# Moving the last three modulation chunks of a two-layer diffusion step from attention to the end of the first mixture of experts

### What does this kernel compute?

```python
for layer in range(2):                       # layer 0: attention, layer 1: SSD (Mamba-2)
    sh1, sc1, g1, sh2, sc2, g2 = split(silu(cond) @ mod_w[layer] + mod_b[layer], 6)   # cond: c or c_ctx
    h = rms_norm(x, norm1_g[layer]) * (1 + sc1) + sh1
    x = x + g1 * mixer(h)
    h = rms_norm(x, norm2_g[layer]) * (1 + sc2) + sh2
    x = x + g2 * moe(h)                      # 16 experts in 4 groups, top 2 of the top group
```

### What does the change do?

Chunks 21, 22 and 23 leave steps 34, 36 and 38 of attention. They become a batch of their own, multiplied after the last surplus pack and before `combine`, in the place of nothing else: the matmuls without use stay. Their weights go to three pages of the experts' ring (at 18, 22 and 5), requested when the last ring pack is done and as the first surplus pack of the last trip has been multiplied (gate and up; down). The rows of the layer-1 modulation are turned and stored then, too, and `MS` and `COND` move to pages that stay untouched until there.

```diff
--- before.py
+++ after.py
@@ -116,8 +116,8 @@
         bias_cols = COLS0[:, 2 * KD:2 * KD + 4 * MB_ROWS]
         g1_cols = COLS0[:, 2 * KD + 4 * MB_ROWS:].rearrange("p (l k) -> p l k", l=2)
         MODC = page(49.25, 8 * MB_ROWS).rearrange("p (c b) -> p c b", c=2)
-        MS = page(22.5, 256)
-        COND = page(22, KD * 64).rearrange("p (k c) -> p k c", c=64)
+        MS = page(52, 256)
+        COND = page(52.5, KD * 64).rearrange("p (k c) -> p k c", c=64)
         MROW = page(49.5, 2 * P, 3 * MB_ROWS).rearrange("b (c n) -> b c n", c=2)
 
         EX = [page(at, 4 * PG).rearrange("p (k n) -> p k n", k=KD) for at in (28, 23)]
@@ -184,16 +184,19 @@
                 return []
             return ([4] if k == 3 else []) if q < 2 else ([0, 1], [2], [3], [4])[k]
 
+        GAP = 21
+        GAPW = [page(at, 4 * PG).rearrange("p (k n) -> p k n", k=KD) for at in (18, 22, 5)]
+
         def mod_number(s):
-            return 6 + (s - 4) // 2 if s % 2 == 0 and 4 <= s < PAIRS else None
+            return 6 + (s - 4) // 2 if s % 2 == 0 and 4 <= s <= 2 * (GAP - 6) + 2 else None
 
         def sums_taken(n):
             return 0 if n < 1 else 1 if n < 3 else 2 if n < 7 else n - 4
 
-        BATCHES = [(0, 2), (2, 4), (4, 12), (12, 24)]
+        BATCHES = [(0, 2), (2, 4), (4, 12), (12, GAP), (GAP, 24)]
         CHUNK_AT = (0, 2, 1, 3)
         SPANS = ((0, 0, P), (1, P, 2 * P), (1, 2 * P, TOK))
-        TURN_AFTER = {2 * (n1 - 6) + 3: b for b, (n0, n1) in enumerate(BATCHES) if n0 >= 4}
+        TURN_AFTER = {2 * (n1 - 6) + 3: b for b, (n0, n1) in enumerate(BATCHES) if 4 <= n0 < GAP}
 
 
         RW = sb("RW", [P, KD + 1, NE])
@@ -466,7 +469,7 @@
             xs_c = xs_d[1:1 + ROWS].rearrange("(a p) n -> a (p n)", p=P).rearrange("a (q c m) -> a q c m", c=5, m=256)
             ys_c = ys_d[1:1 + ROWS].rearrange("(a p) n -> a (p n)", p=P).rearrange("a (q c m) -> a q c m", c=4, m=256)
             sp.wait_ge(s_zero, 2)
-            for r0, rounds, l, b0 in ((0, 3, 0, 6), (3, 6, 1, 0)):
+            for r0, rounds, l, b0 in ((0, 3, 0, 6), (3, 4, 1, 0)):
                 with sp.Fori(0, rounds) as i:
                     for m, j in enumerate((0, 2)):
                         sp.wait_ge(s_wused[j], i + (r0 + 1))
@@ -479,7 +482,12 @@
                             sp.dma_start(ys_c[i * 2 + (12 + m)], zeros.unsqueeze(1).to_broadcast([P, 4, 256])).then_inc(s_rows, 16)
                 if l == 0:
                     load_wo(1)
-            sp.wait_ge(s_wused[0], 10)
+            sp.wait_ge(s_wused[0], 8)
+            sp.dma_start(WS[0], wv[1][8]).then_inc(s_w[0], 16)
+            for piece in range(20, 24):
+                sp.dma_start(xs_c[piece], zeros[0:104].unsqueeze(1).to_broadcast([104, 5, 256])).then_inc(s_rows, 16)
+                sp.dma_start(ys_c[piece], zeros.unsqueeze(1).to_broadcast([P, 4, 256])).then_inc(s_rows, 16)
+            sp.wait_ge(s_wused[0], 9)
             load_wo(0)
 
 
@@ -505,7 +513,7 @@
                     sp.dma_start(WD[m], dv[e]).then_inc(pk["ldn"][m], 16)
 
                 if l == 0:
-                    sp.wait_ge(s_wused[2], 10)
+                    sp.wait_ge(s_wused[2], 8)
                     load_in(0, 0)
                     sp.wait_ge(s_oev, HALVES)
                     load_in(1, 1)
@@ -573,6 +581,12 @@
 
 
             ipv = in_proj[0].rearrange("(k p) n -> p k n", p=P)
+            sp.wait_ge(PK["gu"], PACKS)
+            sp.dma_start(GAPW[0], wv[1][9]).then_inc(s_ex[0], 16)
+            sp.wait_ge(PK["gu"], trips_of(sp, 0) * 2 + (PACKS - 1))
+            sp.dma_start(GAPW[1], wv[1][10]).then_inc(s_ex[1], 16)
+            sp.wait_ge(PK["dn"], trips_of(sp, 0) * 2 + (PACKS - 1))
+            sp.dma_start(GAPW[2], wv[1][11]).then_inc(s_ex[0], 16)
             sp.wait_ge(PK["gu"], trips_of(sp, 0) * 2 + PACKS)
             sp.dma_start(CWR[0:5, :], conv_w[0]).then_inc(s_ssdin, 16)
             sp.dma_start(CWR[5:6, :], conv_b).then_inc(s_ssdin, 16)
@@ -737,7 +751,7 @@
                 b = next(b for b, (n0, n1) in enumerate(BATCHES) if n0 <= n < n1)
                 n0, n1 = BATCHES[b]
                 at, c0 = 30 - 2 * (n - n0), 0 if bank == 7 else 2 * P
-                first, final = (n0, n1 - 1) if b < 2 else (4, 7) if n < 8 else (n, n)
+                first, final = (n0, n1 - 1) if b in (0, 1, 4) else (4, 7) if n < 8 else (n, n)
                 if n == first:
                     pe.wait_ge(s_mcols, b)
                     pe.wait_ge(s_ms, sums_taken(n - 1))
@@ -751,7 +765,7 @@
 
             def mod_turn(b, bank):
 
-                pe.wait_ge(s_ms, sums_taken(BATCHES[b][1] - 1))
+                pe.wait_ge(s_ms, sums_taken(BATCHES[b][1] - 1) if b < 4 else sums_taken(GAP - 1) + 1)
                 w = 2 * (BATCHES[b][1] - BATCHES[b][0])
                 for m in range(4):
                     for r in range(2):
@@ -952,7 +966,7 @@
                     pe.wait_ge(s_rs, 3)
                     mod_rows(0, 2, 7)
 
-            pe.wait_ge(s_w[0], 16 * 15)
+            pe.wait_ge(s_w[0], 16 * 14)
             pe.wait_ge(s_w[1], 16 * 6)
             pe.wait_ge(s_ptd, len(by_dve))
             pe.wait_ge(s_pta, len(by_act))
@@ -960,8 +974,6 @@
                 pe.wait_ge(s_oev, 2 * t + 2)
                 if t == 1:
                     pe.wait_ge(s_oev, HALVES)
-                    pe.wait_ge(s_mcols, 4)
-                    mod_rows(2, 4, 3)
                 if t >= 2:
                     pe.wait_ge(s_opm, t - 1)
                 for j in range(2):
@@ -1085,6 +1097,10 @@
 
             moe(0)
 
+            pe.wait_ge(PK["ycopy"], trips_of(pe, 0) * 2 + PACKS)
+            for n, (ex, count) in zip(range(GAP, 24), ((0, 5), (1, 4), (0, 5))):
+                pe.wait_ge(s_ex[ex], 16 * count)
+                mod_chunk(GAPW[n - GAP], n, 5, s_exused[ex])
             pe.wait_ge(s_ssdin, 112)
             for a in range(24):
                 last = nc.tensor.transpose(ps[:, 7, a * 6:(a + 1) * 6], CWR[0:6, a * P:(a + 1) * P], ident[0:6, 0:6])
@@ -1099,12 +1115,17 @@
                 if t == NT - 1:
                     last.then_inc(s_pre_pe, 1)
 
-            fill(6, 7, 320, 192)
+            mod_turn(4, 5)
+            fill(6, 3, 320, 192)
+            pe.wait_ge(s_mcols, 5)
+            mod_rows(2, 4, 5)
             pe.wait_ge(ES["gat"][0], 32)
             fill(6, 19, 320, 192)
             for t in range(NT):
                 if t >= 1:
                     fill(6, 9 if t == 1 else 2, 320, 192)
+                if t == 1:
+                    pe.wait_ge(s_mrow, 2)
                 norm_transpose(2, t)
                 if t >= 1:
                     step_product(t - 1)
@@ -1330,7 +1351,7 @@
                 if b == 0 and n == 1:
                     pe.wait_ge(s_y, SG * 5 + 1)
                 if t == 0:
-                    sem, count = ((s_wbc, 32 * SG + 16), (s_w[0], 16 * 16), (s_w[2], 16 * 12), (s_w[1], 16 * 7))[2 * a + b]
+                    sem, count = ((s_wbc, 32 * SG + 16), (s_w[0], 16 * 15), (s_w[2], 16 * 10), (s_w[1], 16 * 7))[2 * a + b]
                     pe.wait_ge(sem, count)
                 w = WO[a][b]
                 for k in range(KD):
@@ -1507,9 +1528,6 @@
                         act.wait_ge(s_x1, l * (NT + 1) + t + 1)
                         order(nc.scalar.activation(SQX, X[:, t, :], ACT.Square, accum_out=ssq[:, t:t + 1]))
                         nc.scalar.activation(ssq[:, t:t + 1], ssq[:, t:t + 1], ACT.Sqrt, scale=1.0 / D, bias=eps[:, :]).then_inc(s_sd, 1)
-                    if l == 0 and t == 0:
-                        act.wait_ge(s_modst[0], 16)
-                        mod_rows_out(2, 4, 2, 3)
 
             def moe(l):
                 second_norm(l)
@@ -1599,6 +1617,8 @@
                     last.then_inc(s_hT, 1)
 
                 if l == 0:
+                    act.wait_ge(s_modst[0], 16)
+                    mod_rows_out(2, 4, 2, 5)
                     act.wait_ge(s_mc, 3)
                 for t in range(NT + (2 if l == 0 else 0)):
                     if l == 0 and 1 <= t <= NT:
@@ -1662,6 +1682,7 @@
             conv_in(0)
             conv_in(1)
             act.wait_ge(s_pre_pe, 3)
+            act.wait_ge(s_modst[1], 16)
             for i, dst in enumerate((CUM, EA, sp0, CD)):
                 nc.scalar.activation(dst, ps[:, (4, 4, 5, 7)[i], 0:320].rearrange("p (t d h) -> p t d h", t=NT, d=2),
                                      ACT.Copy if i == 0 else ACT.Exp).then_inc(s_pre_act, 1)
@@ -2184,6 +2205,11 @@
                                                 AB[:, 1, 1, cc, k:k + 1], ALU.mult, ALU.add)
                     last.then_inc(s_apd, 1)
 
+                if l == 0:
+                    dve.wait_ge(s_exused[0], 5)
+                    dve.wait_ge(s_exused[1], 4)
+                    V_.tensor_copy(MS, ps[:, 5, 2 * P:4 * P]).then_inc(s_ms, 1)
+                    mod_columns(4, 5)
                 for t in range(NT + (2 if l == 0 else 0)):
                     if t < NT:
                         combine(t)
@@ -2300,6 +2326,7 @@
```

(3 more changed lines are left out.)

### What does the profiler show before the change?

How to read it: one execution, slowest core, us unless ns; L and a number is a source line. 1 busy time by engine, 2 the same in 40 slices (tenths; PEclk the granted TensorE clock), 3 DMA queues, 4 the chain that set the end, 5 groups by cost and what they waited for, 6 DMA issues and landing times.

```text
span 1528.4 us, 19704 instructions
## 1 busy us (share of the span) xinstructions
PE 1446.7 (95%) x7585; PEld 773.9 (51%) x7585; DVE 744.4 (49%) x1267; ACT 513.1 (34%) x1205; POOL 176.8 (12%) x177
## 2 busy tenths in 40 slices
PE   6999899999989999999999999999999999899992
PEld 4444544444455333386557567567565445633331
DVE  1143566563453343258667667676662033533333
ACT  4112445542121111154483483573660011111111
POOL 0121100000002000020230320410410100200002
PEclk9999999999999999989999999999999999999996
DMA  9601999886058999782343143243174112899995
GB/s 345 250 1 54 344 314 355 270 281 224 8 200 342 407 418 404 310 302 65 119 138 105 61 138 110 69 124 111 41 273 182 58 67 83 351 405 419 407 404 220
DMA packets 129985, 335.47 MB, mean 219 GB/s; under 512 B 8711, under 2 KB 44448, under 8 KB 119648
## 3 DMA queue, kind: packets, MB, share of 16 engines
q1 hardware_dynamic: 109046, 272.11, 48.8%
q0 software_dynamic: 8496, 31.33, 5.5%
q10 hardware_dynamic: 12352, 30.79, 5.1%
HBM read 281.92 MB, written 52.27 MB: 219 GB/s over the span
## 4 chain that ended last, share of the span: by engine, by line
PE 83%; DVE 5%; DMA 4%; ACT 3%; issue 2%; POOL 2%; SPq 1%; POOLq 0%; ACTq 0%; DVEq 0%
PE ps L1021 13%; PE ps L1170 11%; PE ps L1337 9%; PE ps L1226 9%; PE ps L802 7%; PE ps L1042 7%; PE ps L969 5%; PE ps L747 2%; PE ps L1316 2%; DMA mem<-in_mod_w 2%; PE ps L893 2%; PE ps L877 2%; PE ps L1308 2%; PE ps L1005 2%; PE ps L995 1%
## 5 line engine op out<-in xcount | busy, mean ns | idle before, releaser
L1021 PE MATMUL ps<-mem 128*32 128x512 f32 (+1 forms) x1408 | 198.1, 594 | 2.1 <-ACT mem L1526 2.1
L1170 PE MATMUL ps<-mem 128*128 128x320 f32 x616 | 169.9, 433 | 0.6 <-ACT mem L1672 0.6
L1226 PE MATMUL ps<-mem 128*128 128x512 f32 x320 | 144.6, 592 | 0.0
L1337 PE MATMUL ps<-mem 128*128 128x512 f32 x320 | 139.0, 593 | 0.4 <-DVE mem L2314 0.4
L1170 PEld LDWEIGHTS ps<-mem 128*128 128x128 f32 x616 | 115.3, 190 | 46.2 <-ACT mem L1672 0.9
L1021 PEld LDWEIGHTS ps<-mem 128*32 128x32 f32 (+1 forms) x1408 | 59.0, 117 | 123.3 <-issue 123.1
L802 PE MATMUL ps<-mem 128*128 128x512 f32 x240 | 106.6, 601 | 0.6 <-DVE mem L1853 0.6
L1042 PE MATMUL ps<-mem 128*32 128x512 f32 (+1 forms) x704 | 101.9, 595 | 2.9 <-ACT mem L1540 2.9
L1337 PEld LDWEIGHTS ps<-mem 128*128 128x128 f32 x320 | 60.2, 190 | 73.8 <-issue 73.1
L1687 ACT ACTIVATE mem<-mem,small 128x128 f32<-128x128 f32 x320 | 95.1, 390 | 5.5 <-DMA mem<-cum_rows 5.5
L1226 PEld LDWEIGHTS ps<-mem 128*128 128x128 f32 x320 | 59.3, 190 | 65.7 <-issue 65.0
(11 more groups left out here) (359 smaller groups left out, 2048.4 us busy)
## 6 DMA issues: line engine op xcount, KB each, us to landing
mem<-in_mod_w SPq DMA_DIRECT2D x24, 2048.0 KB, 13.0
mem<-in_expert_w_gate SPq DMA_DIRECT2D x40, 1024.0 KB, 10.3
mem<-in_expert_w_up SPq DMA_DIRECT2D x40, 1024.0 KB, 13.5
mem<-in_expert_w_down SPq DMA_DIRECT2D x40, 1024.0 KB, 15.4
mem<-cum_rows SPq DMA_DIRECT2D x40, 512.0 KB, 4.8
slot_results<-mem ACTq DMA_DIRECT2D x28, 512.0 KB, 7.9
mem<-slot_rows ACTq DMA_DIRECT2D x26, 520.0 KB, 9.9
slot_rows<-mem SPq DMA_DIRECT2D x24, 520.0 KB
```

Of the source, the lines that this page charges most:

```text
L1021: last = nc.tensor.matmul(ps[c:c + w, 2 + j, :], XGT[j][:, k, c:c + w], GUW[l][m][:, :, k, :], start=(k == 0), stop=(k == KD - 1))
L1170: last = nc.tensor.matmul(ps[:, bank, 0:HALF], w[:, k, :], x[:, k, :], start=(k == 0), stop=(k == HK - 1))
L1226: last = nc.tensor.matmul(ps[:, ZBANK[t], :], HT[:, k, t * P:(t + 1) * P], WZ[2 * k // KD][:, k % (KD // 2), :], start=(k == 0), stop=(k = ...
L1337: last = nc.tensor.matmul(ps[:, 4 + (n + 1) % 4, :], YT[b][:, k, t * P:(t + 1) * P], w[:, k, :], start=(b == 0 and k == 0), stop=(b == 1 a ...
```

### What were the times without the change?

| what | value |
|---|---|
| median of three | 1532.29 us (1531.32 to 1537.09) |
| profiled execution | 1530.19 us, span 1528.4 us, mean granted clock 0.985 |
| PE busy | 1446.7 us (95%) |
| DVE / ACT / POOL busy | 744.4 / 513.1 / 176.8 us |
| chain that ended last, by engine | PE 83%, DVE 5%, DMA 4%, ACT 3% |
| L1021, gate and up products (PE) | 198.1 us in 1408 matmuls |
| modulation weights | 24 requests of 2048 KB, median 13.0 us to landing |

### What was predicted before the run?

TensorE was taken to set attention's pace, and the last store and gathers the stretch before the combination. Attention's 4.2 us less and the store's 3 us more gave 1.2 us less, 1531.1 us, range 1525.5 to 1537.

### What happened to the run time?

Run time went up by 0.55%.

| | kernel before | changed kernel |
|---|---|---|
| median of 16 runs each | 1535.08 us | 1542.24 us |
| ratio of the two, 95% interval | | 1.0055 (1.0043 to 1.0067): 8.4 us more (6.6 to 10.3) |
| span of the profiled execution | 1528.4 us | 1538.9 us |
| first product of the output projection | 365.1 us | 363.8 us |
| store of the last result issued, landed after | 648.6 us, 3.1 us | 647.0 us, 6.2 us |

The plain medians differ by 7.2 us; differences end to end are given by the ratio and its interval throughout. Times inside the program are each of one traced execution.

What follows compares the result with a forecast made beforehand.

Steps and rivals of the forecast that it cites:

- Attention: In attention, three chunks leave TensorE's chain; 1.4 us each was taken, so 4.2 us less.
- The mechanism: In attention, not all 5.6 us of TensorE work comes back, since freed steps wait for ScalarE's 0.77 us at the softmax.
- The traffic: After the experts' loads, 6.3 MB queue until about 654.4 us; last store about 6 us instead of 3.1, gathers 3 us later.
- The step that failed: Between last surplus pack and combination, three chunks of 1.86 us fit under store and gathers; third product ends near 656.5 us.
- The second half of that step: Between last surplus pack and combination, TensorE is not the limit and the matmuls without use bound nothing.
- a way to the other side: Before the combination, backlog delays SSD inputs and columns, clock is low, VectorE combines 8 us late: 1536 us; slower, chance 0.07.
- the forecast had 3: Behind the last result's store, slowed by the backlog, the gathers and all after them start 3 us later.

### Why was the prediction wrong?

The change was forecast at 1531.1 us, 1.2 us less than before, with a range up to 1537; it took 1542.24 us, 8.4 us more than before by the ratio. The main cause is that the three moved chunks are multiplied only when the weights of the last have landed. They then hold the first addition of the experts' results, and all of TensorE's work up to the SSD, behind them. With the third chunk's weights on a semaphore of their own and nothing else altered, the kernel took 3.1 us more than before instead of 8.4: this shared wait is 5.3 us of the loss (about 3 to 8, by the two intervals), and 6.3 of the 10.6 us by which the stretch from the last store to the SSD's first product grew. Most of the 6.3 us stand in one row: behind the last landing TensorE had 7.21 us of products to do, and 1.93 with the own semaphore. The clock has a part in the 7.21, since with no weights to wait for the same 96 matmuls took 5.39 us at a granted clock of 1.00.

Attention was to give 4.2 us, 1.4 a chunk. With the chunks left out altogether it gave 2.9 us (1.1 to 4.6) end to end, and in the traces of the six kernels without these chunks in attention 0.8 to 2.4 us. The kernel before takes 53.2 us from the start of chunk 20's products to the output projection:

```profile
312.04 1.86 PE ps L747 x32
...
365.27 13.73 PE ps L969 x32
```

The changed kernel takes 52.2 (L761 and L981 are the same two lines):

```profile
311.80 1.87 PE ps L761 x32
...
320.15 1.70 PE ps L773 x16
...
363.99 27.47 PE ps L981 x64
```

TensorE does 5.6 us less work there and waits for the softmax instead. In two traces of kernels with the chunks gone, without a fall of the clock, the stretch took about 50.8 us. In this one the clock fell near its end, as it did in three more kernels with the chunks gone, and the stretch took 52.2 to 52.4 us (busy us, granted clock, DMA share, GB/s of the changed kernel):

```profile
350.00:352.00 2.00, 0.57 (x4) 0.33 (x4) 1.40 (x6) 1.39 (x4) 0.00 (x0) 1.00 0.00 0
352.00:354.00 2.00, 1.60 (x8) 0.62 (x8) 0.69 (x1) 1.30 (x6) 0.00 (x0) 0.95 0.00 0
354.00:356.00 2.00, 2.00 (x11) 1.94 (x10) 0.69 (x1) 0.00 (x0) 0.00 (x0) 0.50 0.00 0
```

The kernel before was busy for 5.9 of these 6 us, at 1.00. With the chunks gone TensorE was busy for 2.2 of the 4 us from 350 to 354 us, but so it was in all six kernels, and in two of them the clock stayed up; what decides it was not found out. The mechanism was right and the term too large.

The traffic was forecast as a backlog until 654.4 us, and a store of the last result of 6 us instead of 3.1. The backlog lasted until 657.2 us, 2.8 later, and the store took 6.2. This step held, with the landing a little later than forecast. The Trainium skill, "DMA: Bandwidth & Descriptors", section "Queues, rings and completion order", says that each DMA engine takes turns between the queues that have work for it, packet by packet; the trace agrees, as the store, on ScalarE's queue, was slowed to twice its time and landed 4 us ahead of the last of the 6.3 MB on the other queue.

The step that failed is the one between: "Three chunks of 1.86 us fit under these, since the matmuls without use there bound nothing", with the third chunk's product at 656.5 us. It left room for one product of 1.86 us behind the last landing, as if each chunk were multiplied as it lands. The diff says otherwise: the first chunk's wait is for 16 times 5 on a semaphore that three early chunks and two of the new ones raise, so it waits for the third. The products began at 657.3 us, took 7.2 us, partly at the lower clock (granted 0.50 from 655 to 660 us and 0.90 in the 5 us after), and ended at 664.5. The same page of the Trainium skill, section "Why a DMA increments its semaphore by 16 and not by 1", advises one semaphore per buffer in flight, since with a shared one the wait for the first transfer can pass on the increments of the second. The wait for the full count of both is the safe way to share one; no run here tried the unsafe one, and the run with an own semaphore shows what the safe one costs.

The second half of that step failed too. Once the combination starts late, the matmuls without use are no longer hidden behind it. TensorE runs without a break from 657.3 us to 691.8, and turns the first normed tile at 677.0 us, though VectorE had it ready at 674.0. With 9 instead of 19 of them, and the own semaphore, the stretch is 2.2 us shorter than with the own semaphore alone, of which up to 1.3 us may be the clock's, and its chain goes through the gathers once more; the same cut in the kernel before changed its time by a factor of 0.9994 (0.9981 to 1.0006). This half is shown less firmly than the first: end to end, the kernels with the own semaphore and with or without the cut are not told apart.

The prediction did name a way to the other side: the backlog holds the small inputs and the columns, the clock is low, VectorE combines 8 us late. VectorE did start 8.9 us later. The time given for it, 1536 us, and the chance of 0.07 for a slower kernel were too low, and it named neither the shared count nor the products behind it.

The rest of the loss is in the traffic and in the place. Counted from the kernel without weights and products, which took 2.9 us less than before, the change costs 11.3 us: 5.3 for the shared wait and 6.0 for the rest, of which the forecast had 3. With the weights requested and no products made, the kernel took 4.5 us more than before (1.7 to 7.2), against 2.9 less with neither. There, the SSD's small inputs came behind the weights in the queue and landed at 659.9 us, and the turn of the chunks' sums stood behind them in TensorE's program. So the traffic holds TensorE up alike in all of these kernels, and the shared wait comes on top, with the products of two more chunks behind the landing: TensorE can go on with its row 10.2 us after the issue of the last store in the changed kernel, 9.9 with the own semaphore (its last chunk), 10.4 with the weights requested and not multiplied, and 3.4 in the kernel before. With products on whatever the pages held, and no requests, the stretch was 2.2 us longer than before. How the rest splits between the store, the small inputs and the place of the products was not taken apart further.

### What carries over to other kernels?

Work that "fits under" a wait must be given by when its operands are there and by what is queued behind it on the same engine, and not only by its length: here 5.6 us of products, put into a stretch of 39 us in which TensorE was not the limit, made it 10.6 us longer. When transfers share a semaphore, read the count of each wait: the first consumer may be waiting for the last transfer. And a stretch in which the DMA engines stand idle right after a backlog is not free room for a request that joins the backlog: the small urgent transfers come behind it.

### What did the runs show of the hardware?

Issuing a transfer can itself take long when earlier ones of the same queue have not landed: the second and third chunk's requests held the issuing engine for 7.20 and 5.26 us, where the first took 0.38, and a 32 KB request of the SSD's inputs took 6.08 us behind them, against 0.57 before.

TensorE's clock depended on what stood in front, and it was low without a long idle stretch too: the same 16 matmuls of the turn took 1.88 us after products, and 3.51 us, at a granted clock of 0.50, where TensorE had been idle for 7.7 us and then had only turned the convolution weights. With neither weights nor products they took as long (3.58 us in both time lines), though TensorE had stood idle for only 2.1 us, ahead of a pack's rows and the convolution weights. And in the kernel before, the clock was 0.50 from 655 to 660 us with TensorE busy throughout, on matmuls without use. In the changed kernel the SSD's first 16 products took 8.06 instead of 7.09 us, at a granted clock of 0.66 from 695 to 700 us, though TensorE had worked almost without a break since 657.3 us, on small matmuls; why the clock fell there was not found out.
